# Turning the exponentials of an attention stage by transposition instead of by products with the identity

### What does this kernel compute?

```python
SEQ = 512; D_HEADS = 8; D_KV_GROUPS = 2; HEAD_DIM = 64; MEM_TOKENS = 256; M_HEADS = 4

def masked_softmax(s, mask):
    s = jnp.where(mask, s, -jnp.inf)
    m = jnp.max(s, axis=-1, keepdims=True)
    m = jnp.where(jnp.isfinite(m), m, 0.0)
    e = jnp.where(mask, jnp.exp(s - m), 0.0)
    return e / jnp.maximum(jnp.sum(e, axis=-1, keepdims=True), jnp.finfo(jnp.float32).tiny)

# nsa, for one block of 128 queries
s = jnp.einsum('bgrqd,bgqkd->bgrqk', qi, ksel).astype(jnp.float32) * scale
p_s = masked_softmax(s, (kpos <= qpos[:, None])[:, :, None])
o_s = jnp.einsum('bgrqk,bgqkd->bgrqd', p_s.astype(vsel.dtype), vsel)
s = jnp.einsum('bgrqd,bgkd->bgrqk', qi, kwi).astype(jnp.float32) * scale
p_w = masked_softmax(s, (wpos[None, :] >= 0) & (dpos >= 0) & (dpos < WINDOW))
o_w = jnp.einsum('bgrqk,bgkd->bgrqd', p_w.astype(vwi.dtype), vwi)
return gt[..., 0:1] * o_c + gt[..., 1:2] * o_s + gt[..., 2:3] * o_w

# memory_attention
s = jnp.einsum('bshd,bmhd->bhsm', q, k).astype(jnp.float32) * (HEAD_DIM ** -0.5)
p = jax.nn.softmax(s, axis=-1)
return jnp.einsum('bhsm,bmhd->bshd', p.astype(v.dtype), v).reshape(Bz, S, M_WIDTH)
```

### What was edited?

In `turn_probs` of `attend_twins` each block of exponentials was turned by a product with the identity as the moving operand; now it is turned by the transpose operation with the same operands. There are 192 such blocks. The order of the work, the waits, the banks and all else stay.

```diff
@@ -822,7 +822,7 @@
                     compressed.clear(pe)
                 for m in range(2):
                     for a in range(0, units[u]["n"], P):
-                        ins = nc.tensor.matmul(kit.ps[:, 4 + m, a:a + P], probs[:, u % 3, m, a:a + P], kit.ident, start=True, stop=True)
+                        ins = nc.tensor.transpose(kit.ps[:, 4 + m, a:a + P], probs[:, u % 3, m, a:a + P], kit.ident)
                 ins.then_inc(turned.sem, 1)
 
             def sum_values(u):
```

### What does the profiler show before the change?

How to read it: one execution, slowest core, us unless ns; L and a number is a source line. 1 busy time by engine, 2 the same in 40 slices (tenths; PEclk the granted TensorE clock), 3 DMA queues, 4 the chain that set the end, 5 groups by cost and what they waited for, 6 DMA issues and landing times. The chain is left out here.

```text
span 2955.3 us, 42669 instructions
## 1 busy us (share of the span) xinstructions
PE 2790.2 (94%) x18132; PEld 1610.7 (55%) x18132; DVE 1132.5 (38%) x2238; ACT 674.1 (23%) x1568; POOL 298.2 (10%) x384
## 2 busy tenths in 40 slices
PE   8999999999999899999999999999999899899988
PEld 3344674446685455568988754664445444344443
DVE  1052461196453289526666565430013211111111
ACT  3110341011343364223333145320001000000000
POOL 0000120000010000006657202000000000000000
PEclk9999999998999899999999999999999899999999
DMA  6451014241001411001101322014211899999998
GB/s 214 175 209 60 1 37 127 73 85 59 1 1 60 181 57 52 19 24 62 39 26 37 130 67 93 1 74 163 85 57 60 339 422 422 422 422 421 422 422 351
DMA packets 130243, 441.23 MB, mean 149 GB/s; under 512 B 21462, under 2 KB 36442, under 8 KB 102529
## 3 DMA queue, kind: packets, MB, share of 16 engines
q1 hardware_dynamic: 130054, 438.50, 38.6%
HBM read 428.21 MB, written 10.26 MB: 148 GB/s over the span
## 5 line engine op out<-in xcount | busy, mean ns | idle before, releaser
L373 PE MATMUL banks<-weight_ring,rows_turned 128*128 128x512 f32 (+1 forms) x1280 | 543.8, 584 | 3.2 <-DMA rows_turned<-h_park 2.5
L373 PEld LDWEIGHTS banks<-weight_ring,rows_turned 128*128 128x128 f32 x1280 | 239.7, 194 | 296.1 <-issue 293.2
L2772 PE MATMUL banks<-rows_turned,weight_ring 128*128 128x512 f32 (+1 forms) x640 | 225.4, 511 | 1.3 <-PEq L1437 1.3
L2772 PEld LDWEIGHTS banks<-rows_turned,weight_ring 128*128 128x128 f32 x640 | 122.4, 191 | 95.9 <-issue 86.7
L4482 DVE TENSOR_TENSOR hidden<-hidden,banks 128x512 f32<-128x512 f32 (+1 forms) x24 | 14.0, 638 | 322.5 <-PE banks L4370 322.5
L4370 PE MATMUL banks<-expert_weights_early,modulation_rows 128*64 128x512 f32 (+1 forms) x528 | 106.9, 558 | 7.4 <-DMA expert_weights_early<-in_w_up 7.4
L4370 PE MATMUL banks<-weight_ring,modulation_rows 128*64 128x512 f32 (+1 forms) x528 | 106.9, 558 | 7.4 <-DMA weight_ring<-in_w_up 7.4
L373 PE MATMUL banks<-weight_ring,branch_turned 128*128 128x512 f32 x256 | 112.5, 593 | 0.8 <-ACT branch_turned L3724 0.8
L4370 PE MATMUL banks<-expert_weights_late,modulation_rows 128*64 128x512 f32 (+1 forms) x480 | 97.3, 558 | 10.5 <-DMA expert_weights_late<-in_w_up 10.5
L4456 POOL TENSOR_TENSOR choice_weighted<-choice,affinity 128x128 f32<-128x128 f32 x32 | 11.8, 401 | 916.6 <-PE banks L4394 522.2
L3163 PE MATMUL banks<-weight_ring 64*64 64x64 f32 x1920 | 83.2, 224 | 15.3 <-DVE weight_ring L3446 14.2
(11 more groups left out here) (575 smaller groups left out, 4729.8 us busy)
## 6 DMA issues: line engine op xcount, KB each, us to landing
weight_ring<-in_w_gate SPq DMA_DIRECT2D x24, 1408.0 KB, 22.9
expert_weights_early<-in_w_up SPq DMA_DIRECT2D x24, 1408.0 KB, 27.2
weight_ring<-in_l_w_in SPq DMA_DIRECT2D x15, 2048.0 KB, 11.6
expert_weights_late<-in_w_down SPq DMA_DIRECT2D x28, 1024.0 KB, 25.8
expert_weights_early<-in_w_gate SPq DMA_DIRECT2D x20, 1408.0 KB, 24.4
expert_weights_late<-in_w_up SPq DMA_DIRECT2D x20, 1408.0 KB, 26.2
expert_weights_late<-in_w_gate SPq DMA_DIRECT2D x20, 1408.0 KB, 23.3
weight_ring<-in_w_up SPq DMA_DIRECT2D x20, 1408.0 KB, 26.2
```

The costliest lines, as they stand in the source:

```text
L373: ins = kit.nc.tensor.matmul(self.bank(u), lhsT, rhs, start=(k == 0), stop=(k == nk - 1))
L2772: ins = nc.tensor.matmul(kit.ps[:, bank(u), 0:n], w[:, k, f * P:(f + 1) * P], hT[:, k, h0:h0 + n], start=(k == 0), stop=(k == KD - 1))
```

### What were the times without the change?

| | |
|---|---|
| median of 3 runs | 2961.14 us (2956.75 to 2966.33) |
| profiled execution | 2957.11 us, span 2955.3 us |
| TensorE (PE) busy | 2790.2 us, 94% |
| weight loads (PEld) busy | 1610.7 us, 55% |
| VectorE (DVE) busy | 1132.5 us, 38% |
| ScalarE (ACT) busy | 674.1 us, 23% |
| GpSimd (POOL) busy | 298.2 us, 10% |
| turning on the changed line | 791.9 to 907.9 us of the span |

### What did the forecast say?

TensorE's own work was taken to bound the second layer's attention. Saving 23.0 us, less 1.8 for waits and 0.7 for the shortest units, gave 20.5: 2961.1 - 20.5 = 2940.6 us, range 2934 to 2948.

### Faster or slower?

The edit hardly moved the run time (-0.33%).

| | before | changed |
|---|---|---|
| median | 2958.77 us (20 runs, 2954.31 to 2966.33) | 2951.04 us (20 runs, 2935.20 to 2959.16) |
| ratio, 95% interval | | 0.9967 (0.9956 to 0.9977) |
| profiled execution | 2957.11 us, span 2955.3 | 2955.79 us, span 2954.0 |

The change saves 7.7 us, a little over a third of the 20.5 us forecast. The runs of the changed kernel spread over 24 us where those of before spread over 12, and each run's mean granted clock goes with its time: 2935.2 us at 0.979, six runs of 2941.6 to 2943.1 at 0.976 or 0.977, and nine of 2954.6 to 2959.2 at 0.969 to 0.971. The other four lie at 2946.6 to 2951.2 at 0.973 or 0.974. The spread is therefore part of the result.

The account below looks back on a forecast made before the run.

Parts of the forecast that it names:

- TensorE bounds the stage: Second layer's attention: TensorE busy 116.44 of 117.10 us, so cutting its work should shorten the span.
- products are replaced at 0.120 us a block: Turning in the second layer's attention: 0.222 us a block by products, 0.102 by transposition; 192 blocks save 23.0 us.
- The waits at the ends of groups: First value sums waiting for VectorE to empty the banks: longer waits over four boundaries take back up to 1.8 us.
- The 0.7 us taken off: Eight shortest units: VectorE idles only 0.37 us a unit against 0.24 saved, so 0.7 us is deducted.
- nothing takes the gain back and the clock stays at full: Behind the attention: no transfer runs in the stretch, later loads start earlier, so nothing should take the 20.5 us back.
- A falling clock: Behind the relieved attention, lower clock or later weight load returns the gain and 10 us more, 2971 us; slower: 0.02.

### Why the prediction fell short

**The main cause of the outcome.** The change cuts TensorE's work by 23.0 us in its stage, but behind a longer wait, and with thinner units, TensorE's clock falls to half in the stage's last two groups, and that takes most of the gain back. This is seen in the profile; 13 of the 20 runs have a mean clock of 0.969 to 0.974, lower than any of the 49 runs of the kernel before that were timed beside the experiments. The profiled run shows the clock at 0.50 from 865 to 915 us. Of the 16.9 us gained up to the wait ahead of the n = 128 group, 3.9 us were left at the end of the stage; a memory unit (one of the last group, memory attention) took 3.80 us in place of 2.56. With one more difference, two blocks transposed three times each just ahead of the n = 128 group, TensorE waited 0.55 us there and not 0.98, the clock stayed at full through the stage's profile and the kernel took 2936.25 us beside 2959.34 (0.9918, 0.9905 to 0.9931), against 2951.04 beside 2958.77 with the plain change.

**That TensorE bounds the stage, and that products are replaced at 0.120 us a block: right.** Eight blocks of an n = 512 unit take 0.93 us in place of 1.89, 0.120 us a block less, or 23.0 us for 192. With the clock kept up by the two blocks transposed three times, the profile shows the stage 21.8 us shorter (101.66 us in place of 123.46). The whole kernel's 23.1 us agrees with that within its interval and no closer. The Trainium skill (TensorE: Matmul & The Clock Gate, Terms) calls the transpose mode four times faster for FP32. Here a block takes 0.116 us in place of 0.236 (1.89 / 8), a factor of two, so the measurement decides.

**The waits at the ends of groups: right in kind, somewhat too large in size.** They were put at up to 1.8 us more. With the clock kept up they sum to 0.31 + 0.55 + 0.71 = 1.57 us, against 0.47 + 0.19 = 0.66 before, 0.9 us more, and 0.43 us of extra transpositions stand in the place of one of them: 1.3 us in all. The 0.7 us taken off because VectorE would bound the eight shortest units was too large as well: with the clock kept up these units gained 0.20 us each of the 0.24 saved (1.26 us in place of 1.46), some 0.3 us in all. As prices of time both hardly matter. What was missed is what one of the waits does to the clock.

**That nothing takes the gain back and the clock stays at full: wrong, and this is the step that failed.** The prediction read a clock of 1.00 for the stage before the change and 1.00 for a later attention that already transposes, and carried it over with no term for a fall. The fall cost about 18 us in the profile: from the first value sum of the n = 128 group to the next stage's turning passed 48.10 us (863.79 to 911.89), against 30.19 with the clock kept up (868.77 to 898.96). That later attention is no like case. Its timeline in the kernel before:

```profile
1850.28 1.46 PE L4122 MATMUL banks<-small 128*128 128x384 f32 x4
1851.67 0.92 PE L4125 MATMUL banks<-small 64*128 64x384 f32 x4
1852.51 0.87 PE L4135 MATMUL banks<-constants,probs 128*128 128x128 f32 x6
1853.22 1.50 PE L4145 MATMUL banks<-keys_values,probs_turned 128*128 128x128 f32 x12
```

Its units have scores of 384 columns in two rounds and value sums of 128 columns, while here the last groups have scores of 128 or 256 columns and value sums of 64, with a wait of up to 1 us ahead. That these differences are the reason was not tested. A falling clock was named as the strongest way to a worse time and given too little chance, and as something behind the change rather than inside it.

**A range too narrow.** The forecast was 2940.6 with 2934 to 2948. Nine of the twenty runs lie in it, seven of them at 2935.2 to 2943.1, and the median at 2951.04. The range had no room for a second outcome with the clock down.

**Is it the transposition as a kind of operation?** The Trainium skill (TensorE: Matmul & The Clock Gate, Part 4: PE-mode transpose) says that the full clock does not engage for transpositions, which do not count as busy time in the same way. If they did not count at all, the clock would have fallen also with every block transposed twice. It did not: the last two groups ran at 1.00, and the kernel took 2958.78 us, ratio 0.9999 (0.9989 to 1.0010). A fallen clock also came back in the memory group with its blocks transposed twice, at about 881 us, as it did at about 880 with its blocks turned by products. So the measurements speak against the strong form of the rule. A weaker form, that transpositions hold the clock less well than products, stays open: with products in the memory group the kernel took 2939.13 us, with doubled transpositions 2946.53, 7.4 us more, though at full clock a memory unit takes 2.49 us with doubled transpositions and 2.56 with products.

**What stays open.** The wait alone is not the cause in most runs. With products everywhere and the wait lengthened to 1.19 us, the median moved by 2.6 us, within its interval of no change (1.0011, 0.9998 to 1.0024), though one profiled run showed the fall and a return after 17 us. Transpositions with a shorter wait hold the clock, and a longer wait with products holds it in most runs; the two together lose it in most. Which of the two weighs more was not measured, and no run shortened the wait without giving TensorE more to do in its place. The changed kernel was not timed side by side with the experiments; they are compared through the kernel before, whose medians lay between 2958.77 and 2960.48 throughout. The changed kernel has one trace. Its six runs near 2942 us have none: their mean clock of 0.976 or 0.977 can mean that the clock came back sooner in this stage, or that it stayed up here and was lost elsewhere. The profiled run with two blocks transposed three times took 2944.20 us at 0.976 with the stage at full clock; from 250 to 500 us, in code that is the same, it had 0.97 where the kernel before had 0.99.

### What carries over to other kernels?

When TensorE is made faster in a stage of small units, look at where it will wait next and how thin its work becomes, for the clock can take the gain back, here behind a wait of 0.98 us. Take the mean granted clock of every run, not of one profile, and read the profile's clock by stretches, since a mean does not say where it was lost. A busy share of 100% says nothing on the clock: TensorE was busy without a gap in the memory units that ran at half speed. A little extra work in the place of a wait can be worth many times its length, here 0.4 us for about 15 (23.1 us gained in place of 7.7).

### What did the runs show of the hardware?

Units whose records fill TensorE without a gap can still leave the clock at 0.50. It stayed there from 865 us to the end of the stage's work at about 906, in the last group with eight records of value sums of 64 columns at 1.81 us, scores at 1.23 and four transpositions at 1.11 for each memory unit; the records overlap. In the profile with each block of the memory group transposed twice the clock was back at 1.00 within about 3 us of the first such turning. A float32 transposition of 128x128 leaves one record where the product with the identity leaves two, and takes half the time at full clock (0.116 us in place of 0.236). At half clock the memory unit took 3.80 us where with products at full clock it took 2.56, so the clock cost more than transposing had saved in it (4 x 0.12 us). With transpositions at full clock it took 2.06 us (883.75 to 885.81 in the profile with two blocks transposed three times).
